# Unused places of a token table moved beyond the bound of an indirect gather, in the second expert stage of a two-block model

**Profiler page.** One profiled execution on the slowest core, in us unless ns is written; L12 is line 12 of the kernel. 1 busy time (PEld: TensorE's weight loads), 2 busy tenths in 40 slices (PEclk: granted clock), 3 DMA queues, 4 the chain that ended last, 5 costly groups with the idle time before them and its releaser, 6 DMA issues. The chain is left out here.

```text
span 4408.0 us, 51781 instructions
## 1 busy us (share of the span) xinstructions
PE 3621.0 (82%) x18146; PEld 2901.7 (66%) x18146; DVE 2642.3 (60%) x3034; ACT 1978.5 (45%) x2427; POOL 788.5 (18%) x679
## 2 busy tenths in 40 slices
PE   5999799478677599995899998885789748999982
PEld 3877566477654488884777776464577637777771
DVE  3264377366556699896444332788433338888875
ACT  2153055344321477774222231573444216777762
POOL 0010300233220022222100000232342011111113
PEclk7999999689887799997999998597899869999996
DMA  5254430544245799997422222242421819999995
GB/s 204 69 206 164 165 121 11 139 126 134 96 150 199 258 387 396 391 397 264 130 79 70 85 73 78 74 146 98 139 68 42 181 56 366 392 392 392 392 345 202
DMA packets 448484, 846.06 MB, mean 192 GB/s; under 512 B 90855, under 2 KB 196519, under 8 KB 442155
## 3 DMA queue, kind: packets, MB, share of 16 engines
q1 hardware_dynamic: 409374, 733.76, 47.4%
q0 software_dynamic: 26704, 92.08, 6.0%
q10 hardware_dynamic: 12224, 17.83, 1.1%
HBM read 702.15 MB, written 136.70 MB: 190 GB/s over the span
## 5 line engine op out<-in xcount | busy, mean ns | idle before, releaser
L1453 DVE TENSOR_TENSOR exp_w_rest<-exp_raw,exp_w_top 128x2048 fp32r<-128x2048 f32 x402 | 912.5, 2289 | 189.2 <-ACT exp_w_top L1359 187.1
L1359 ACT CAST exp_w_top<-exp_raw 128x2048 fp32r<-128x2048 f32 x402 | 768.2, 1916 | 260.8 <-DMA exp_raw<-in_moe_w 107.3
L1260 PE MATMUL exp_up<-exp_w_top,exp_xt_top 128*128 128x512 f32 x1072 | 426.3, 398 | 8.4 <-DVE exp_xt_rest L1458 5.5
L1262 PE MATMUL exp_up<-exp_w_top,exp_xt_rest 128*128 128x512 f32 x1072 | 423.0, 395 | 0.0
L1261 PE MATMUL exp_up<-exp_w_rest,exp_xt_top 128*128 128x512 f32 x1072 | 421.9, 394 | 0.0
L3693 PE MATMUL proj_acc<-proj_h_top,proj_w_top 128*128 128x512 f32 (+1 forms) x848 | 331.5, 391 | 14.0 <-DVE proj_h_rest L3586 8.2
L3695 PE MATMUL proj_acc<-proj_h_top,proj_w_rest 128*128 128x512 f32 (+1 forms) x848 | 320.8, 378 | 0.0
L3694 PE MATMUL proj_acc<-proj_h_rest,proj_w_top 128*128 128x512 f32 (+1 forms) x848 | 320.8, 378 | 0.0
L1260 PEld LDWEIGHTS exp_up<-exp_w_top,exp_xt_top 128*128 128x128 f32 x1072 | 204.5, 191 | 53.0 <-issue 10.5
L1262 PEld LDWEIGHTS exp_up<-exp_w_top,exp_xt_rest 128*128 128x128 f32 x1072 | 203.8, 190 | 44.9
L1261 PEld LDWEIGHTS exp_up<-exp_w_rest,exp_xt_top 128*128 128x128 f32 x1072 | 204.5, 191 | 43.6
(11 more groups left out here) (583 smaller groups left out, 8280.0 us busy)
## 6 DMA issues: line engine op xcount, KB each, us to landing
exp_raw<-in_moe_w SPq DMA_DIRECT2D x210, 1024.0 KB, 13.4
exp_raw<-in_w_gate SPq DMA_DIRECT2D x64, 1024.0 KB, 11.7
exp_raw<-in_w_up SPq DMA_DIRECT2D x64, 1024.0 KB, 10.7
exp_raw<-in_w_down SPq DMA_DIRECT2D x64, 1024.0 KB, 11.4
proj_raw<-in_w_in SPq DMA_DIRECT2D x39, 1024.0 KB, 5.3
proj_raw<-in_w_mod SPq DMA_DIRECT2D x24, 1024.0 KB, 4.9
scratch_rows<-exp_y POOLq DMA_DIRECT2D x35, 512.0 KB
gdn_x<-scratch_g_t SPq DMA_DIRECT2D x16, 768.0 KB, 7.9
```

What stands on the lines that cost most here:

```text
L1260: pe.matmul(out, l_top, w_top[s][:, cs], start=(kk == 0), stop=False)
L1262: last = pe.matmul(out, l_rest, w_top[s][:, cs], start=False, stop=(kk == n_k - 1))
L1359: act.copy(w_top[slot(at, u, Q)][:, :], raw[slot(at, u, R)][:, :]).then_inc(top_done, 1)
L1453: dve.tensor_tensor(w_rest[s][:, :], raw[slot(at, u, R)][:, :], w_top[s][:, :].bitcast(F32), ALU.subtract).then_inc(rest_done, 1)
```

**Starting point.**

| what | before |
| --- | --- |
| median of 3 runs (lowest to highest) | 4414.98 us (4413.22 to 4415.23) |
| the profiled execution's own time | 4409.68 us |
| its span | 4408.0 us |
| mean granted TensorE clock | 0.899 of full speed |
| TensorE busy | 3621.0 us (82%) |
| VectorE busy | 2642.3 us (60%) |
| ScalarE busy | 1978.5 us (45%) |
| GpSimd busy | 788.5 us (18%) |
| gathers of rows in the second expert stage | 36, first start at 3632.0 us, last at 4314.5 us |
| stores of results in that stage | 35 |
| weight pieces of 1 MB in that stage | 210 |

**Computes.**

```python
    eid = (g_sel[:, None] * EXP_PER_GROUP + e_loc).reshape(-1)
    tok = jnp.repeat(jnp.arange(T, dtype=jnp.int32), TOP_K_INNER)
    order = jnp.argsort(eid)
    counts = jnp.bincount(eid, length=N_EXPERTS_2)
    padded = (counts + MOE_BLOCK - 1) // MOE_BLOCK * MOE_BLOCK
    dest = pstart[eid_s] + jnp.arange(A) - start[eid_s]
    row_tok = jnp.zeros((n_rows,), jnp.int32).at[dest].set(tok[order])
    xs = xf[row_tok].reshape(n_blk, MOE_BLOCK, D_)

    def expert_block(args):
        xb, e = args
        hid = jax.nn.silu(xb @ w1[e]) * (xb @ w3[e])
        return hid @ w2[e]

    ys = lax.map(expert_block, (xs, blk_exp)).reshape(n_rows, D_)
    out = jax.ops.segment_sum(ys * row_gate[:, None], row_tok, num_segments=T)
```

**Modification.** The table's places now start at 2048 in place of 0, and so does the index column behind the last block. In the second expert phase the gather has the bound 1023: an index beyond it is no error, and its row isn't fetched, so that the buffer's row keeps what it held. Both buffers are set to 0 once, at the start of the phase. In the first expert phase the gather is as before.

```diff
+NO_TOKEN = 2 * SEQ
...
             @block.gpsimd
             def _(pool):
+                if extra is not None:
+                    pool.memset(xe[:, :, :], 0.0)
                 pool.wait_ge(idx_in, 32 if gates is not None else 16)
+
+                def skip(n):
+
+                    return {} if extra is None else {"bounds_check": n - 1, "oob_is_err": False}
...
                     pool.indirect_dma_start(out=xe[:, par, :], out_offset=None, in_=x_n,
-                                            in_offset=bass.IndirectOffsetOnAxis(ap=ib[:, par:par + 1], axis=0)).then_inc(xe_in[par], 16)
+                                            in_offset=bass.IndirectOffsetOnAxis(ap=ib[:, par:par + 1], axis=0), **skip(SEQ)).then_inc(xe_in[par], 16)
...
                 if extra is not None:
-                    pool.memset(ib_all[:, total:total + 1], 0)
+                    pool.memset(ib_all[:, total:total + 1], NO_TOKEN)
...
-                pool.memset(zrow[:, :], 0).then_inc(zeroed, 1)
+                pool.memset(zrow[:, :], NO_TOKEN).then_inc(zeroed, 1)
```

**Predicted.** In the second expert stage's steady part, full DMA engines (392 GB/s) and TensorE, busy 95 to 98%, were taken as close limits. Gains of 16 us over 35 blocks and 2 us at the start and the end gave 4397 us, range 4383 to 4412.

**After the run.** About level: a run takes 0.23% less time than it did.

The changed kernel takes 4399.41 us in the median of 9 runs (4394.98 to 4406.21), the kernel before 4412.19 us in 9 runs (4405.08 to 4415.23). The ratio, taken of the means, is 0.9977 with a 95% interval of 0.9968 to 0.9987: faster, by some 10 us (the medians are 12.8 us apart). The profiled execution took 4403.38 us, its span is 4401.7 us.

A forecast was written before the change was run, and what follows sets the result against it.

The forecast's parts named there:

- the chain of waits: Second expert stage: transposes wait for the row split (19.1 us in 450), it for weights (51.3); earlier weights should shrink this.
- bound for "faster": Whole kernel: faster by over 0.2% got chance 0.74, within 0.2% got 0.21.
- the saved bytes as one pool: Second expert stage gathers: 2560 unfetched rows, 10.5 MB, are 26.7 us at 392 GB/s, about 0.7 us on each of 35 blocks.
- The limit by TensorE: Second expert stage: TensorE idles 4.7 us of 100; 466 matmuls instead of 445 allow 4.5% of some 600 us, 27 us.
- The expected 0.45 us a block: Second expert stage: 0.45 us gained on each of 35 blocks, 16 us, from 0.9 us of TensorE idle time a block.
- The 2 us at the start and the end: A further gain of 2 us at the start and the end, beside the 16 us of the blocks.
- A longer time: Whole kernel: the change makes it slower, chance 0.05.
- The clearing of the buffers: Added clearing runs while GpSimd waits for the index table; GpSimd has over 80% of its time free.

**Why the prediction was right, and which of its steps missed.**

**The main cause.** In the second expert stage weights, gathers and stores keep the DMA engines full (share 1.05 at 392 GB/s before), ScalarE waited 51.3 us of 450 for weights, and from the 5th interval between stores on every other one was 19.4 to 19.6 us. The change takes 10.47 MB of unused rows off those engines, and blocks that took 19.5 us come down to TensorE's 17.8 us. Between the first and the 30th result store that is 540.4 us before and 530.8 us after, and the whole kernel went from 4412.19 to 4399.41 us (ratio 0.9977, 0.9968 to 0.9987). With nearly all rows skipped, those that the result needs too, and nothing else changed, the ratio was 0.9949 and the same stretch took 516.6 us. With every row still fetched, but the unused places naming different rows, the time didn't move (ratio 0.9996, 0.9986 to 1.0006), so it is not the repeated reading of one row that was expensive.

**Forecast 4397 us, measured 4399.41 us.** The direction and the chain of waits held (weights land earlier, the row split behind them comes earlier, the transposes wait less): ScalarE's wait for weights fell from 51.3 to 39.2 us and the wait of the transposes from 19.1 to 11.0 us, in 450 us. That the two times lie so close is in part luck. The forecast took 18 us off a base of 4414.98 us; the gain is some 10 us by the ratio, and the base in the nine runs is 2.8 us lower. The interval of the ratio, 0.13 to 0.32% faster, also takes in the 0.2% that the forecast set as its bound for "faster".

**The step that missed: the saved bytes as one pool, with the same gain for every block.** The forecast spread the saved bytes over all sixteen engines and gave each block 0.45 us, about half of TensorE's idle time. As the packets ran, the saving is not even. Those of a gather came in chains of four (eight rows as two chains, 36 rows as eight with four more rows behind one), as if each run of four places had its engine. By that reading, the engine that serves places 0 to 3 and 32 to 35 still fetches 238 of its 288 rows (36 gathers of 8), counted over the blocks by their used rows, while the least used one fetches 48. The fullest one drops a row only where a block has fewer than 36 used rows. That the weight pieces wait for this one is the author's inference, as no record names an engine; the time between result stores, in us, follows it in the main:

| intervals between stores | used rows of the gathers issued in them | rows that the fullest engine drops, by that reading | before | after | after, with the used places spread |
| --- | --- | --- | --- | --- | --- |
| 1st to 10th | 36 to 128 | 0 | 183.8 | 180.4 | 178.6 |
| 11th to 20th | 6 to 66 | 34 | 187.4 | 182.4 | 180.0 |
| 21st to 28th | 40 to 128 | 0 | 149.9 | 150.3 | 144.4 |
| 29th | 24 | 4 | 19.4 | 17.7 | 17.6 |

In the 21st to 28th interval a third of the rows was skipped and nothing was gained; with the used places spread, the same bytes gave 5.5 us there. In the 11th to 20th, 34 rows at 166 ns are 5.6 us, an estimate for the fullest engine alone, and 5.0 us were gained. The other gains this count doesn't explain. The 1.6 us of the last interval came also in the two kernels that still fetch every row, with the unused places naming different rows and with the used places spread (17.9 and 17.8 us), and of the 3.4 us in the first ten they had 1.4 and 0.3 us; the rest, 2 to 3 us, stays open.

Over all 29 intervals the spread places gave 520.5 us and a ratio of 0.9962 (0.995 to 0.9975), while the spreading without skipped rows gave 538.2 us and 1.0008 (0.9999 to 1.0017). So about half of the possible gain, 10.3 of 19.9 us, was lost to unevenness. This rests on the stage in one trace of each; the ratios of the whole times overlap in their intervals.

**The limit by TensorE was right in kind.** The forecast allowed 27 us at the most; with nearly no gathered bytes, TensorE is busy 100% and 23.8 us are gained between the stores. The expected 0.45 us a block was 0.33 us (9.6 us in 29 blocks).

**The 2 us at the start and the end didn't come.** From the index load to the first store it is 66.1 us before and 66.3 us after. The three further blocks took 82.0 us before and 81.6 us after.

**A longer time, to which the forecast gave 0.05, didn't come.** By the count above the fullest engine keeps all its rows in the 21st to 28th interval, and nothing was gained there (149.9 us before, 150.3 us after). But 11 of the 35 blocks have 34 or fewer used rows, and there even this engine drops rows: the 11th to 20th interval went from 187.4 to 182.4 us. The gathers were hardly later: they landed after 8.2 us in place of 7.9 us in the median, and the first four, which run before any store, took GpSimd 1.02 to 1.09 us in place of 0.96 to 1.01. The clearing of the buffers, 1.80 us on GpSimd, ended at 3628.9 us, before the index table was in (3632.3 us), and moved nothing.

**What to carry to other kernels.**

When transfers are thinned out, read from the packet records how those that remain run, and don't go by the saved sum: here a third of the rows of eight gathers was skipped and nothing was gained (149.9 us before, 150.3 us after). Spread the used rows where they run in few chains: here a renumbering of places (2.8 us by the medians where no row is skipped, not clear of the noise) took gathers of 36 and of 62 rows from 8 packets in flight to 14, and the same bytes gave 5.5 us in those eight blocks. And read the floor from the intervals between blocks before hoping for the whole sum: blocks that already ran at TensorE's pace, 17.8 to 17.9 us, gained nothing.

**What the runs showed of the hardware that was not expected.**

- A row beyond the gather's bound still has its packet: 26704 packets on the software queue before and after, 2560 of them now of 4 bytes and 9 ns in the median, against 166 ns for a gathered row of 4 KB. It costs next to nothing: with nearly all rows skipped, none of the 29 intervals between stores took over 17.92 us.
- The used rows of a gather, which fill its places from 0 upwards, ran in chains of four, and up to 64 of them in eight chains: eight rows ran as two chains of four, and 36 rows took 1.72 us from the first packet's start to the last one's, where 30 rows took 0.82 us. With the used places spread, gathers of 36 and of 62 rows had 14 packets in flight in place of 8. A fixed engine for each place, eight of the sixteen for the first 64, would fit this; the records don't name the engine.
- A DMA share of 1.04 was read both where ScalarE waited 39.2 us for weights, at 385 GB/s, and where it no longer waited, at 383 GB/s. No run shows why. The median time of a piece from issue to landing goes with the waits: 13.8 us before (51.3 us of waits), 13.3 us with unused rows skipped (39.2 us), 11.8 us with the used places spread as well (10.4 us), 7.7 us with nearly all rows skipped (none).
